# Token mixer of a streaming encoder layer: u and y turned by DMAs inside SBUF, own z normed once, own units and y squares read from PSUM by ScalarE

### Which function is being tuned?

```python
z = rms_norm(h, p["mix_pre_g"])
proj = z @ p["w_in"] + p["b_in"]
u_ssm = proj[..., :D_SSM]                       # 512 channels, feeds the SSM
u_pool = proj[..., D_SSM:D_SSM + D_POOL]        # 512 channels, feeds the pooling
gates = jax.nn.sigmoid(proj[..., D_SSM + D_POOL:])
g_ssm, g_pool = jnp.split(gates, 2, axis=-1)
# s5_branch(u): v = B u per group of 16 channels; s = scan(a, v); y = C s + D u
y = jax.nn.gelu(y).astype(u.dtype)
a, g = jnp.split(y @ w_glu + b_glu, 2, axis=-1)
y_ssm = a * jax.nn.sigmoid(g)
y_pool = pool_branch(u_pool, hist, pos0, p["pool_w"], p["pool_scale"])
merged = g_ssm * y_ssm + g_pool * y_pool
h = h + rms_norm(merged @ p["w_out"], p["mix_post_g"])
```

### Which lines change?

- u: each biased tile is sent by four DMAs of ScalarE's queue from SBUF to SBUF, each taking 128 channels of one frame phase (512 bytes a row) to 16 partitions. The DRAM scratch and SyncE's two loads are gone.
- y: each tile of 8 phases x 16 channels is sent by eight DMAs, each from 16 partitions to 128 rows of 17 values. SyncE's two loads are gone.
- own units: z_own is multiplied by the norm once, 8 tiles on VectorE; the 20 results are then read by ScalarE out of the bank, without VectorE's scale.
- y's square is made by ScalarE from the bank, and VectorE's copy of y out of the bank is gone.
- order: states 0 comes ahead of pool 3 and gate 0, four gates instead of two follow gelu 3, a fourth own unit is loaded early (into tb), SyncE's weights and tables are reordered, ScalarE's copies of the own frames come ahead of u's biases.

```diff
-OWN_SLOTS, OWN_EARLY = 12, 3
+OWN_SLOTS, OWN_EARLY = 12, 4
 MIX_ORDER = [(what, int(i)) for what, i in (step.split() for step in """
-    pool 0, pool 1, pool 2, pool 3, gate 0, states 0, gate 1, gate 2, ends 0, states 1, gate 3, gate 4, ends 1, y 0, states 2, gelu 0,
-    gate 5, gate 6, gate 7, ends 2, y 1, states 3, gelu 1, gate 8, gate 9, gate 10, ends 3, y 2, gelu 2, gate 11, gate 12, gate 13,
-    y 3, gelu 3, gate 14, gate 15""".split(","))]
+    pool 0, pool 1, pool 2, states 0, pool 3, gate 0, ends 0, states 1, gate 1, gate 2, gate 3, ends 1, y 0, states 2, gelu 0,
+    gate 4, gate 5, gate 6, ends 2, y 1, states 3, gelu 1, gate 7, gate 8, gate 9, ends 3, y 2, gelu 2, gate 10, gate 11,
+    y 3, gelu 3, gate 12, gate 13, gate 14, gate 15""".split(","))]
...
+        def turn_u(act, n):
+
+            for s in range(SB):
+                f = SB * (n // 4) + s
+                act.dma_start(view(*ur_at[n % 4], 8 * K)[GC * f:GC * f + GC, :], u_half[n % 4][:, K * s:K * s + K]
+                              ).then_inc(u_turned[n % 4], 16)
+
+        def act_bias(act, n):
+
             if n < 8:
-                dst, src, r = ta[:, n % 2, :], u_bank(n)[:, :], rstd[:, cols(n // 4)]
-            elif n < 12:
...
+                act.wait_ge(m_scaled, n + 1)
+                src = ta[:, n % 2, :]
             else:
...
+                act.wait_ge(pe_block, n + 1)
+                src = MIX_RING[(n - 8) % 4]
...
                 if n >= 4:
-                    act.wait_ge(u_stored[n % 4], 16)
+                    act.wait_ge(u_turned[n % 4], 16 * SB)
                 nc.scalar.activation(u_half[n % 4], src, ACT.Identity, bias=vec(V_BIN + n % 4)).then_inc(m_out, 1)
                 act.wait_ge(m_out, n + 1)
-                frames = slice(SB * (n // 4), SB * (n // 4) + SB)
-                act.dma_start(u_dram[n % 4, frames].rearrange("s p k -> p s k"), by_frame(u_half[n % 4], K)).then_inc(u_stored[n % 4], 16)
+                turn_u(act, n)
...
+        def dve_norm_own(dve):
             dve.wait_ge(r_own_done, 1)
+            dve.wait_ge(z_own_done, 2 * DT)
+            for m in range(DT):
+                tt(z_own[:, m, :], z_own[:, m, :], r_own, ALU.mult).then_inc(r_own_done, 1)
...
-        def sp_ur(sp, pair):
...
-            sp.dma_start(view(*both, 2, 8 * K), src[:, first:first + 2]).then_inc(ur_loaded[pair], 16)
...
         def pe_states(pe, j):
...
-            pe.wait_ge(ur_loaded[j // 2], 16)
+            pe.wait_ge(u_turned[j], 16 * L)
...
+        def act_square_y(act, j):
+            act.wait_ge(y_mm, j + 1)
             if j >= 2:
...
+                act.wait_ge(y_full, j - 1)
+            nc.scalar.activation(ya[:, j % 2, :], y_bank(j), ACT.Square).then_inc(y_squared, 1)
...
+        def turn_y(act, j):
+
             act.wait_ge(y_full, j + 1)
...
+            for t in range(L):
+                act.dma_start(y_own[:, j, OWN * t:OWN * t + OWN], yv[GC * t:GC * t + GC, j % 2, :]).then_inc(y_turned[j], 16)
...
-            sp_own(sp, 3, 6)
+            sp_own(sp, 4, 6)
             sp_table(sp, 0)
-            sp_own(sp, 6, 11)
-            sp_ur(sp, 0)
             sp_table(sp, 1)
-            sp_own(sp, 11, 12)
-            sp_ur(sp, 1)
+            sp_own(sp, 6, 9)
             sp_table(sp, 2)
-            sp_own(sp, 12, 15)
+            sp_own(sp, 9, 12)
             sp_table(sp, 3)
-            sp_own(sp, 15, 22)
-            sp_load_y(sp, 0, 2)
-            sp_own(sp, 22, 28)
-            sp_load_y(sp, 2, 4)
-            sp_own(sp, 28, len(OWN_UNITS))
+            sp_own(sp, 12, len(OWN_UNITS))
...
                 z_hi_part(act, 1, m)
+                act_own(act, 0, [m - 2])
             for m in range(DT):
                 square(act, 5, m, xres[1][:, m, :])
-            act_own(act, 0, range(DT))
+            act_own(act, 0, [6, 7])
+            act_own(act, 1, range(DT))
             act_bias(act, 0)
             root(act, 5)
             act_bias(act, 1)
             act_bias(act, 2)
+            act_bias(act, 3)
             row(act, 5)
-            act_bias(act, 3)
-            act_own(act, 1, range(DT))
...
-            for n in range(4, 8):
-                dve_scale(dve, n)
+            dve_scale(dve, 4)
+            dve_scale(dve, 5)
+            dve_norm_own(dve)
+            dve_scale(dve, 6)
+            dve_scale(dve, 7)
+            dve_own(dve, 1)
```

More of the change, by code:

```diff
@@ L194, in layer @@
         taps_dram = scratch("taps_dram", (4, P, 2 * P))
-        u_dram = scratch("u_dram", (4, L, P, K))
-        y_dram = scratch("y_dram", (4, P, 8 * OWN))
         hid_dram = scratch("hid_dram", (len(HID_STORED), PAIRS, P, BW))
@@ L269, in layer @@
         u_half = [view(x_reg, 512 * i, BW) for i in range(4)]
-        ur = [view(x_reg, 2048, 8, K), view(x_reg, 3072, 8, K), view(raw_reg, 0, 8, K), view(raw_reg, 1024, 8, K)]
+        ur_at = [(x_reg, 2048), (x_reg, 3072), (raw_reg, 0), (raw_reg, 1024)]
+        ur = [view(*at, 8, K) for at in ur_at]
         table = [view(big, 20480, T_END), view(ring, 4096, T_END), view(big, 12288, T_END), view(x_reg, 4096, T_END)]
@@ L289, in layer @@
         own_w = [view(r, at, UNIT) for r, at in slot_at]
-        own_early = [view(gates_reg, 0, UNIT), view(gates_reg, UNIT, UNIT), view(ring, 8192, UNIT)]
+        own_early = [view(gates_reg, 0, UNIT), view(gates_reg, UNIT, UNIT), view(ring, 8192, UNIT), view(tb_, 0, UNIT)]
         slot_free = [4] * 8 + [U_END] * 4
@@ L319, in layer @@
             sem(n) for n in "h_own_done z_own_done r_own_done m_scaled m_out".split())
-        u_stored = [sem(f"u_stored{j}") for j in range(4)]
-        ur_loaded = [sem(f"ur_loaded{pair}") for pair in range(2)]
+        u_turned = [sem(f"u_turned{j}") for j in range(4)]
+        y_squared = sem("y_squared")
         table_loaded = [sem(f"table_loaded{j}") for j in range(4)]
@@ L324, in layer @@
             sem(n) for n in "e_mm e_read ssm_step hb_ready y_mm gelu_in sig_done y_full".split())
-        y_stored = [sem(f"y_stored{j}") for j in range(4)]
-        y_loaded, dec_made = sem("y_loaded"), sem("dec_made")
+        y_turned = [sem(f"y_turned{j}") for j in range(4)]
+        dec_made = sem("dec_made")
         window_step, pooled, rest_stored = (sem(n) for n in "window_step pooled rest_stored".split())
@@ L1356, in pe_own @@
             pe.wait_ge(loaded, count)
-            if u == 3:
+            if u < 3:
+                pe.wait_ge(m_scaled, n - 3)
+            elif u == 3:
                 pe.wait_ge(row_done, 4)
             else:
-                pe.wait_ge(m_scaled, n - 3)
-            if u == 0:
-                pe.wait_ge(z_own_done, 2 * DT)
+                pe.wait_ge(m_out, n - 3)
             out = MIX_RING[(n - 8) % 4][:, 0:w]
             for k in range(DT):
+                if u == 0:
+                    pe.wait_ge(r_own_done, k + 2)
                 z = z_own[:, k, :] if what == "pool" else own_only(z_own[:, k, :])
@@ L1379, in dve_scale @@
                 dve.wait_ge(m_out, n - 1)
+            tt(ta[:, n % 2, :], u_bank(n)[:, :], rstd[:, cols(n // 4)], ALU.mult).then_inc(m_scaled, 1)
+        def turn_u(act, n):
[4 more added lines that the diff above has]
+        def act_bias(act, n):
             if n < 8:
-                dst, src, r = ta[:, n % 2, :], u_bank(n)[:, :], rstd[:, cols(n // 4)]
-            elif n < 12:
-                dst, src, r = ta[:, n % 2, 0:NZ], MIX_RING[(n - 8) % 4][:, 0:NZ], r_own
-            else:
[L1385 to L1391, removed]
+                act.wait_ge(m_scaled, n + 1)
+                src = ta[:, n % 2, :]
+            else:
+                act.wait_ge(pe_block, n + 1)
+                src = MIX_RING[(n - 8) % 4]
             if n < 8:
@@ L1395, in act_bias @@
                     act.wait_ge(z_own_done, DT)
+                if n == 2:
+                    act.wait_ge(w_ready, N_STEP + N_SPLITS)
                 if n >= 4:
-                    act.wait_ge(u_stored[n % 4], 16)
+                    act.wait_ge(u_turned[n % 4], 16 * SB)
                 nc.scalar.activation(u_half[n % 4], src, ACT.Identity, bias=vec(V_BIN + n % 4)).then_inc(m_out, 1)
                 act.wait_ge(m_out, n + 1)
-                frames = slice(SB * (n // 4), SB * (n // 4) + SB)
-                act.dma_start(u_dram[n % 4, frames].rearrange("s p k -> p s k"), by_frame(u_half[n % 4], K)).then_inc(u_stored[n % 4], 16)
+                turn_u(act, n)
             elif n < 12:
@@ L1527, in dve_ends @@
             last = slice(K0 - 1, K)
+            if j == 0:
+                dve.wait_ge(pe_block, U_END + OWN_EARLY)
             st.sync()
@@ L1568, in dve_y @@
             dve.wait_ge(y_mm, j + 1)
[L1569 to L1576, removed]
+            y, x = y_bank(j), ya[:, j % 2, :]
+            dve.wait_ge(y_squared, j + 1)
             st.do(ts(x, x, 0.044715, 1.0, ALU.mult, ALU.add))
@@ L1579, in dve_y @@
             tt(x, x, y, ALU.mult).then_inc(gelu_in, 1)
+        def act_square_y(act, j):
+            act.wait_ge(y_mm, j + 1)
```

(38 more changed lines are left out.)

### What did one profiled run look like?

How to read it: one execution, slowest core, us unless ns; L and a number is a source line. 1 busy time by engine, 2 the same in 40 slices (tenths; PEclk the granted TensorE clock), 3 DMA queues, 4 the chain that set the end, 5 groups by cost and what they waited for, 6 DMA issues and landing times.

```text
span 986.2 us, 14094 instructions; the slowest of 8 cores (977.0 to 986.2 us)
## 1 busy us (share of the span) xinstructions
PE 951.4 (96%) x5224; PEld 824.7 (84%) x5224; DVE 625.8 (63%) x1183; ACT 363.4 (37%) x680; POOL 62.6 (6%) x185
## 2 busy tenths in 40 slices
PE   7998999999999999999899999999998979899997
PEld 7887888888888888887688888887887979899997
DVE  3895868787787788764498766688835933322202
ACT  4652243333333433433255546575441112300101
POOL 0000018600000000000000000000007000000000
PEclk7999999999999999999999999999998979999999
DMA  8321623334454546558998786683299859578870
GB/s 248 102 65 53 161 90 101 120 101 118 133 153 141 117 138 169 126 140 180 288 280 227 171 235 192 171 184 95 57 285 293 287 162 317 184 267 286 283 253 23
DMA packets 81812, 172.53 MB, mean 175 GB/s; under 512 B 13008, under 2 KB 26832, under 8 KB 81232
## 3 DMA queue, kind: packets, MB, share of 16 engines
q1 hardware_dynamic: 76944, 169.25, 59.5%
q10 hardware_dynamic: 4800, 2.38, 0.8%
HBM read 141.61 MB, written 32.08 MB: 176 GB/s over the span
## 4 chain that ended last, share of the span: by engine, by line
PE 86%; DMA 7%; DVE 3%; SPq 2%; ACT 1%; issue 1%; ACTq 0%; DVEq 0%
PE bank L512 22%; PE bank L514 21%; PE bank L513 21%; PE bank L1765 8%; PE bank L1791 4%; DMA big_own_sb<-tables_dram 2%; PE bank L1366 2%; PE bank L1675 2%; DMA u_dram<-x_reg_sb 2%; PE bank L1706 2%; DMA x_reg_sb<-x 1%; DMA raw_reg_sb<-w_out 1%; PE bank L604 1%; PE bank L1715 1%; DMA y_dram<-tb_sb 1%
## 5 line engine op out<-in xcount | busy, mean ns | idle before, releaser
L512 PE MATMUL bank<-big_parts_sb,ring_parts_sb 128*128 128x512 f32 x692 | 271.7, 393 | 3.5 <-ACT bank L827 2.6
L514 PE MATMUL bank<-big_parts_sb,ring_parts_sb 128*128 128x512 f32 x692 | 270.1, 390 | 0.0
L513 PE MATMUL bank<-big_parts_sb,ring_parts_sb 128*128 128x512 f32 x692 | 269.9, 390 | 0.0
L406 DVE TENSOR_TENSOR ring_parts_sb<-raw_reg_sb,ring_parts_sb 128x512 fp32r<-128x512 f32 x255 | 173.3, 693 | 114.4 <-ACT ring_parts_sb L401 113.9
L401 ACT ACTIVATE ring_parts_sb<-raw_reg_sb 128x512 fp32r<-128x512 f32 x255 | 155.8, 625 | 136.8 <-PE bank L514 94.9
L512 PEld LDWEIGHTS bank<-big_parts_sb,ring_parts_sb 128*128 128x128 f32 x692 | 130.3, 188 | 32.9 <-ACT bank L827 3.0
L514 PEld LDWEIGHTS bank<-big_parts_sb,ring_parts_sb 128*128 128x128 f32 x692 | 130.2, 188 | 27.5
L513 PEld LDWEIGHTS bank<-big_parts_sb,ring_parts_sb 128*128 128x128 f32 x692 | 130.3, 188 | 26.5
L512 PE MATMUL bank<-ring_parts_sb 128*128 128x512 f32 x308 | 120.8, 392 | 3.4 <-DVE ring_parts_sb L406 3.4
L514 PE MATMUL bank<-ring_parts_sb 128*128 128x512 f32 x308 | 120.4, 391 | 0.0
L513 PE MATMUL bank<-ring_parts_sb 128*128 128x512 f32 x308 | 120.3, 391 | 0.0
(11 more groups left out here) (272 smaller groups left out, 991.1 us busy)
## 6 DMA issues: line engine op xcount, KB each, us to landing
big_own_sb<-w_own SPq DMA_DIRECT2D x100, 512.0 KB, 5.5
raw_reg_sb<-w_gv SPq DMA_DIRECT2D x44, 512.0 KB, 4.7
raw_reg_sb<-hid_dram SPq DMA_DIRECT2D x77, 256.0 KB, 4.9
raw_reg_sb<-w_out SPq DMA_DIRECT2D x55, 256.0 KB, 4.5
tables_dram<-x_reg_sb SPq DMA_DIRECT2D x12, 512.0 KB, 7.4
hid_dram<-ta_sb SPq DMA_DIRECT2D x22, 256.0 KB, 5.7
hid_dram<-gates_reg_sb SPq DMA_DIRECT2D x22, 256.0 KB, 5.3
hid_dram<-ring_own_sb SPq DMA_DIRECT2D x22, 256.0 KB, 5.5
```

The source lines that it names most:

```text
L406: tt(w_lo[i], src, w_hi[i].bitcast(F32), ALU.subtract).then_inc(w_ready, 1)
L512: nc.tensor.matmul(out, ll, rh_, start=first, stop=False, skip_group_check=again)
L513: nc.tensor.matmul(out, lh, rh_, start=False, stop=False, skip_group_check=again)
L514: return nc.tensor.matmul(out, lh, rl, start=False, stop=last, skip_group_check=again)
```

### How fast was the old version?

| what | before |
|---|---|
| time, median of 3 | 985.8 us (985.64 to 986.73) |
| time of the profiled execution | 988.13 us |
| its span on the slowest core (core 3) | 986.2 us |
| spans of the 8 cores | 977.0 to 986.2 us |
| busy: PE, DVE, ACT, POOL | 96%, 63%, 37%, 6% |
| mixer on core 3, from the first own unit to the first GLU product | 731.5 to 813.0 us |
| waits of TensorE in it: before states 0, before states 2, before the GLU product | 4.5, 1.1, 5.7 us |
| the wait before the GLU product on cores 1 and 4 | 3.4, 3.7 us |
| granted TensorE clock, 745 to 755 us / 780 to 790 us / 810 to 820 us | 0.66 / 0.96 / 0.67 |
| DMA share in the same stretches | 0.98 / 0.51 / 0.96 |

### What happened to the run time?

The kernel now needs 2.1% more time.

| what | before | after |
|---|---|---|
| time, median | 985.7 us (984.75 to 986.73) | 1006.3 us (1004.78 to 1008.27) |
| ratio, 95% interval | 1 | 1.021 (1.019 to 1.023) |
| time of the profiled execution / its span | 988.13 / 986.2 us | 1006.33 / 1004.5 us |
| mixer, first own unit to GLU product, mean of the 8 cores (range) | 77.3 us (71.9 to 81.6) | 95.8 us (92.7 to 102.7) |
| waits of TensorE in it, 8 cores | 5.2 to 11.3 us | 17.2 to 26.6 us |

The kernel is 20.5 us slower, and 18.5 us of that lie in the mixer. Its length is read from TensorE's timeline of each core: from the start of pool 0, its wait included, to the start of the first GLU product.

What follows compares the result with a forecast made beforehand. TensorE was taken to set the mixer's end, with 11.3 us of waits on core 3. Gains of 5.7 (y), 1.0 (u), 1.1 (table) and 1.5 (clock), less 1 for slower cores, made 8.3 us: 977.5 us, range 972 to 985.

Steps and rivals of the forecast that it cites:

- An issue costs ScalarE at most 0.37 us, so 1.5 us for a tile of u: ScalarE's queue before the row of norms: four DMAs a tile of u were taken to cost up to 1.5 us.
- About 3.5 of the 4.5 us that TensorE waited before states 0 remain, there or at pool 0: Mixer start: of TensorE's 4.5 us wait for u, about 3.5 us was to stay, so 1.0 us came off.
- y's whole wait before the GLU product, 5.7 us, comes off: Mixer end: direct transfers of y, covered by two more gates, were to remove TensorE's whole 5.7 us wait.
- Table 2 comes earlier, 1.1 us: Before states 2: the table was to leave SyncE's queue earlier, removing TensorE's 1.1 us wait.
- The clock gives 1.5 us back: Mixer matmuls after the gaps: shorter gaps were to give back about 1.5 us, from a clock at 0.66.
- VectorE's removed scales and copies are worth nothing by themselves: Mixer: VectorE and the ring of banks do not stop TensorE there, so removing this work was counted as no gain.
- The way to the other side: ScalarE's queue: starved small DMAs delay biases and evictions, TensorE waits 12 us and more; about 990 us; slower 0.11.

### Why was the prediction wrong?

The forecast was 977.5 us, 8.3 us faster; the kernel took 1006.3 us, 20.5 us slower.

**The main cause** is that ScalarE issues 64 small DMAs, 0.62 us each when the queue is quiet and up to 5.7 us when it is not, all in line ahead of work that TensorE waits for. Of the 20.5 us 18.5 lie in the mixer, from the first own unit to the first GLU product: 95.8 us in the mean of the cores, against 77.3 in the kernel before. With u's 32 DMAs issued by GpSimd, and nothing else changed, the mixer fell to 79.1 us. With y's 32 DMAs replaced by one store a tile to DRAM and SyncE's two loads as well, it fell to 70.9 us and the whole kernel to 0.9946 (0.9926 to 0.9965) of the time before. So 16.7 us are u's issues on ScalarE and 8.2 us y's route on it, and what is left, 6.4 us, is what all the rest of the change gains. That rest is a remainder, so the sum closes by construction; what within it brings the 6.4 us was not separated, nor was y's price measured while ScalarE issued u.

The 16.7 us are not all issue time. A second part of the change works with it: SyncE's queue lost its waits on u, so that 9 MB of tables and weights run ahead of u's second half. With SyncE's waits put back, moving u's issues from ScalarE to GpSimd was worth 6.0 us (87.5 to 81.5 us of mixer). The other 10.7 us need both, and in them ScalarE's lateness is not separated from the landing of its DMAs, which beside the 9 MB took 7 to 30 us where GpSimd's took 6 to 10.

Step by step:

- *An issue costs ScalarE at most 0.37 us, so 1.5 us for a tile of u.* This is the step that failed. The 0.37 us were measured for one DMA of another shape, a store of a whole tile to DRAM. The DMAs of 128 rows of 512 bytes took 0.62 us each, 2.5 us a tile, and 9.3 and 11.3 us for the last two tiles. ScalarE was held from 718 to 763 us on the slowest core, 37.7 us of it by u's issues. The Trainium skill, "DMA: Bandwidth & Descriptors", section "Issuing engines are not separate DMA queues", says that issuing from several engines saves only the sequencer's time to initiate a DMA, "which is usually small relative to the DMA itself". Here that time was a quarter of the quiet landing of 2.5 us, and moving it was worth 6.0 us of mixer with SyncE held, 16.7 without.
- *About 3.5 of the 4.5 us that TensorE waited before states 0 remain, there or at pool 0.* It was 3.9 us before pool 0 and 13.0 us before states 0 on the slowest core; over the eight cores 2.2 to 6.0 and 7.9 to 13.0. The first comes from the sixteen issues of four tiles that stand ahead of the row of norms, where three stood before: it was ready at 732.5 us instead of 726.2. The second comes from two things that meet: the first tile of u's second half was issued at 734.8 us instead of 732.2, and SyncE had begun to send its 9 MB at 731. That tile's last DMA landed 19 us after its issue, when states 0 began. With SyncE's waits put back the wait before states 0 was gone, but the kernel still took 996.2 us; with the waits left out and GpSimd issuing u, it was 1.3 to 3.2 us over the cores.
- *y's whole wait before the GLU product, 5.7 us, comes off.* It did: TensorE waited 0 to 1.0 us there. What was left out is that the eight issues of a y tile, 5.1 to 5.6 us on the slowest core, hold ScalarE while gates wait in its ring of banks and while the next y waits for its square, which the change had given to ScalarE. TensorE waited 3.1 to 4.1 us for a gate's eviction, and VectorE 4.1 to 6.3 us (slowest core) for the squares. With y through DRAM again and GpSimd issuing u, TensorE's wait for a gate's eviction was gone; VectorE waited 5.5 to 7.2 us for one square still. In all, y's new route was a loss of 8.2 us.
- *Table 2 comes earlier, 1.1 us.* There was no wait before states 2; but the same freedom of SyncE's queue put the 9 MB ahead of u.
- *The clock gives 1.5 us back.* With longer gaps instead of shorter ones it went the other way: the granted clock from 731 to 830 us was 0.81 on the slowest core, 0.88 before, and outside TensorE's waits the mixer took 75.4 us where it had taken 69.3. So about 6 of the 18.5 us of the mixer lie outside the waits, which fits the lower clock. States 0 took 3.7 us behind the long wait; on a core where GpSimd issued u and the wait was 1.5 us, it took 2.0.
- *VectorE's removed scales and copies are worth nothing by themselves.* No run tests this alone; they are part of the rest that gains 6.4 us.
- *The way to the other side*, small DMAs that stop ScalarE in u's biases and in the evictions, for about 990 us, named the mechanism and a wait of 12 us and more before states 0. It stayed out of the sum, with 0.11 for a slower kernel, and had no issue time of its own.

The chain of waits that carried the 0.37 us also showed that a transfer took 12.0 us beside SyncE's stream. The sum should have asked what ScalarE does while 32 of them are in the queue. The Trainium skill, "Perfetto Trace Analysis", section "What 'DMA-bound' means", counts as bound on the DMA sequencer a kernel whose issuing engine shows solid DMA slices; ScalarE's 37.7 us of issues within 45 us agree with it.

### What carries over to other kernels?

Count the issues of a change, not only its transfers: an issue here cost 0.5 to 0.6 us of the issuing engine, so eight of them are 4 to 5 us in which that engine reads no bank and makes no square, and one large store with a round trip through DRAM beat them. Give them to an engine that has nothing in line behind or ahead of them: u's issues on idle GpSimd gained 16.7 us of mixer, y's behind the pooling windows lost 4.4. When a load that waited in a queue is taken out, ask what it held back: SyncE's next 9 MB went ahead of the transfers that TensorE needed first. And a wait costs more than its own length where the matmuls behind it run at a lower granted clock.

### What did the runs show of the hardware?

- An issue's length depends on the DMA and on what else is being moved. In the middle it was 0.33 us for y's whole-tile stores to DRAM and 0.37 us for u's, 0.62 us for the 64 KB and 8.5 KB turns inside SBUF on ScalarE, and 0.53 us on GpSimd. For the last two tiles of u the longest issue of ScalarE took 2.7 to 5.7 us over the cores beside SyncE's 9 MB, and 0.9 to 2.7 us with SyncE held. What ScalarE waits for in such an issue, no row shows.
- GpSimd's issues stayed at 0.53 us beside the 9 MB, but it stood still for 5 to 7 us between groups of four of them.
- A turn of 64 KB inside SBUF landed in 2.4 to 2.6 us before the 9 MB were sent (DMA share 0.29 from 723 to 731 us), and beside them in 7 to 30 us when ScalarE had issued it and in 6 to 10 us when GpSimd had.
- With the gaps of the change the granted clock of the mixer fell from 0.88 to 0.95 over the cores to 0.79 to 0.83, and the same matmuls took 6 us longer.
